# Seven places for six expert pieces in a streamed mixture-of-experts layer, with each 2 MB load split in two

### Which function is being tuned?

```python
def _moe(xt, w_router, b_router, w_up_gate, b_up_gate, w_down, b_down):
    logits = (xt @ w_router + b_router).astype(jnp.float32)
    top_vals, top_idx = lax.top_k(logits, TOP_K)
    gates = jax.nn.softmax(top_vals, axis=-1)
    ...
    def expert_block(args):
        xb, e = args
        hgu = xb @ w_up_gate[e] + b_up_gate[e]          # 1024 x 2048: 8 MB
        x_glu = jnp.minimum(hgu[:, :D_EXPERT], SWIGLU_LIMIT)
        x_lin = jnp.clip(hgu[:, D_EXPERT:], -SWIGLU_LIMIT, SWIGLU_LIMIT)
        hact = x_glu * jax.nn.sigmoid(SWIGLU_ALPHA * x_glu) * (x_lin + 1.0)
        return hact @ w_down[e] + b_down[e]              # 1024 x 1024: 4 MB
    ...
    return jnp.zeros((t, d), xt.dtype).at[slot_tok].add(ys * slot_gate[:, None].astype(xt.dtype))
```

### Which lines change?

A seventh place of 2 MB is made from two stretches of SBUF that are free during the loop (ODD_UP). Piece 2 of odd experts goes there, piece 2 of even experts stays in the ring, so that two of them can be held at once. Piece 2 of expert 1 is loaded during the attention part, once the retention mask has been used. Up to expert 20 the queue then loads, in the place where it loaded piece 2 of the next expert, piece 2 of the expert after it; expert 21 loads its other five pieces; from expert 22 the pieces come in order again, piece 2 without a wait. Each load of 2 MB becomes two of 1 MB (8 KB instead of 16 KB in a row for each partition), and TensorE waits for each half on a semaphore of its own; w_used is still signalled for a whole piece. To free the stretches, some scratch tiles move, and a normalised copy of the activations on VectorE is made only in the branch for experts with over 64 tokens. Some semaphores are shared, to make room for the new ones.

```diff
 EXPERT_SLOT = (4, 6, 8, 10, 0, 2)
+TWICE = 2
+IN_ORDER = 21
...
-        return 16 * (before + (ROUNDS if number[key] >= late and s in EXPERT_SLOT else 0))
+        return 16 * (before + (ROUNDS if number[key] >= late else 0))
...
-        landed = {s: ctx.enter_context(nc.semaphore(f"landed{s}")) for s in sorted({*range(RAW), *EXPERT_SLOT})}
+        landed = {s: ctx.enter_context(nc.semaphore(f"landed{s}")) for s in range(RING)}
+        landed_odd = [ctx.enter_context(nc.semaphore(f"landed_odd{k}")) for k in range(2)]
...
+        YSQ = area(19456, 1024)
+        X1SQ = area(14336, 1024)
...
+        ODD_UP = (area(2048, SLOT), cst[:, C_DM:C_DM + SLOT])
...
-            def expert_load(e, j):
+            def expert_load(e, j, first=None):
+
+                up, down = (w_up, w_down_e) if first is None else (w_up[first::2], w_down_e[first::2])
                 if j < UPS:
-                    src = w_up[e, j * 256:(j + 1) * 256, :].rearrange("(p k) n -> p (k n)", p=P)
+                    src = up[e, j * 256:(j + 1) * 256, :].rearrange("(p h k) n -> p h (k n)", p=P, h=2)
                 else:
-                    src = w_down_e[e, (j - UPS) * 512:(j - UPS + 1) * 512, :].rearrange("(p k) n -> p (k n)", p=P)
-                sp.dma_start(slots2(EXPERT_SLOT[j]), src).then_inc(landed[EXPERT_SLOT[j]], 16)
+                    src = down[e, (j - UPS) * 512:(j - UPS + 1) * 512, :].rearrange("(p h k) n -> p h (k n)", p=P, h=2)
+                for h in range(2):
+                    sp.dma_start(slot(EXPERT_SLOT[j] + h), src[:, h, :]).then_inc(landed[EXPERT_SLOT[j] + h], 16)
...
             for j in FIRST_EXPERT[0:2]:
                 first_expert(j)
-            for key in keys[RAW + EARLY_RAW:late]:
+            def odd_expert_load(e, first=None):
+
+                src = (w_up[e] if first is None else w_up[first::2][e])[TWICE * 256:(TWICE + 1) * 256, :].rearrange("(p k) n -> p k n", p=P)
+                for k in range(2):
+                    sp.dma_start(ODD_UP[k], src[:, k, :]).then_inc(landed_odd[k], 16)
+
+            for key in keys[RAW + EARLY_RAW:number["router"]]:
+                load(key)
+            sp.wait_ge(sem("ret_w"), NH)
+            odd_expert_load(1)
+            for key in keys[number["router"]:late]:
                 load(key)
             for j in FIRST_EXPERT[2:]:
                 first_expert(j)
-            with sp.Fori(1, E) as e:
-                expert_loads(e, e)
+
+            def twice_load(i, first):
+
+                if first % 2:
+                    odd_expert_load(i, first)
+                else:
+                    expert_load(i, TWICE, first)
+
+            def next_loads(i, first, early):
+
+                for j in range(PER_EXPERT):
+                    if j == TWICE and not early:
+                        twice_load(i, first)
+                        continue
+                    sp.wait_ge(sem("w_used"), i * (2 * PER_EXPERT) + (first * PER_EXPERT + before_experts - PER_EXPERT + j + 1))
+                    if j == TWICE:
+                        twice_load(i, first + 1)
+                    else:
+                        expert_load(i, j, first)
+
+            with sp.Fori(0, IN_ORDER // 2) as i:
+                next_loads(i, 1, True)
+                next_loads(i, 2, True)
+            for j in range(PER_EXPERT):
+                if j != TWICE:
+                    sp.wait_ge(sem("w_used"), (IN_ORDER - 1) * PER_EXPERT + (before_experts + j + 1))
+                    expert_load(IN_ORDER, j)
+            with sp.Fori(0, (E - IN_ORDER) // 2) as i:
+                next_loads(i, IN_ORDER + 1, False)
+                next_loads(i, IN_ORDER + 2, False)
...
-            def up_chunk(turn, c, x):
+            def up_chunk(turn, c, x, pair=None, odd=False):
+
                 j, k = divmod(c, 2)
                 s = EXPERT_SLOT[j]
-                if k == 0:
-                    pe.wait_ge(landed[s], turn * 16 + 16 * (slot_fills(s) + 1))
                 w = slot(s + k)
+                if j != TWICE:
+                    pe.wait_ge(landed[s + k], turn * 16 + 16 * (slot_fills(s + k) + 1))
+                elif odd:
+                    w = ODD_UP[k]
+                    pe.wait_ge(landed_odd[k], pair * 16 + 16)
+                else:
+                    pe.wait_ge(landed[s + k], pair * 16 + 16 * (slot_fills(s + k) + 1))
...
             def down(turn):
                 for j in range(2):
                     s = EXPERT_SLOT[UPS + j]
-                    pe.wait_ge(landed[s], turn * 16 + 16 * (slot_fills(s) + 1))
                     w = slots2(s).rearrange("p (k n) -> p k n", k=4)
                     for k in range(4):
+                        if k % 2 == 0:
+                            pe.wait_ge(landed[s + k // 2], turn * 16 + 16 * (slot_fills(s + k // 2) + 1))
...
-                        up_chunk(e, c, x[:, c * 256 + q * CAP:c * 256 + (q + 1) * CAP])
+                        up_chunk(e, c, x[:, c * 256 + q * CAP:c * 256 + (q + 1) * CAP], i * GROUP + u // 2, u % 2 == 1)
...
-            for tb in range(NTB):
-                link(ts(XN[:, tb * D:(tb + 1) * D], X[:, tb * D:(tb + 1) * D], stat[:, 6 + tb:7 + tb], None, ALU.mult))
-            dve.wait_ge(sem("flags"), 1)
...
+                dve.wait_ge(sem("w_used"), before_experts + PER_EXPERT * E)
+                for tb in range(NTB):
+                    ts(XN[:, tb * D:(tb + 1) * D], X[:, tb * D:(tb + 1) * D], stat[:, 6 + tb:7 + tb], None,
+                       ALU.mult).then_inc(sem("xn_low"), 1)
+                dve.wait_ge(sem("xn_low"), 2 + NTB)
```

More of the change, by code:

```diff
@@ L207, in build_program @@
         names = ("consts consts_late vecs gains x_in0 x_in1 late_in yb_mid yb_sq ret_gate post_in w_used dve_step act_step vecT_ps vecT "
-                 "rms xn xnT_ps xnT_high xnT w_high w_low yt_high ybT_high pT_high attT_high p_norm attn_out first_rows sb_z_read proj_sb head_sq head_sd "
+                 "rms xn xnT_ps xnT_high xnT w_high w_low yt_high ybT_high attT_high p_norm attn_out first_rows sb_z_read proj_sb head_sq head_sd "
                  "qkT_ps qkT sb_z first_low sb_l sb_m sb_tail sb_t sb_e sb_pv yt trig_r trig "
                  "qk_scaled ret_s ret_w ret_y yb ybT_ps ybT x1 "
-                 "logitT logit_ps neg_max ex mask pos_ps flags gates gT_ps gT "
+                 "logitT route_ps neg_max ex mask flags gates gT "
                  "xn_high xn_low bias_high bias_low onehot weighted sel gathered spread x_slots glu sig h_done hT_ps hT sT_slots y_slots scattered "
                  "ov_onehot ov_gathered ov_x ov_glu ov_sig ov_h ov_hT_ps ov_hT ov_y pass_end "
-                 "x2 pT_ps pT side_rows side_sb ple_gate x3 dtT dt_ps dt_abs dt_sp a_exp adt cum_ps cum_done kv_sb q_sb conv silu_c "
+                 "x2 pT side_sb ple_gate x3 dtT dt_ps dt_abs dt_sp a_exp adt cum_ps cum_done kv_sb q_sb conv silu_c "
                  "qk2 qk2T_ps qk2T s_ps s_max p_exp pT2_ps pT2 o_ps attT gate2 "
@@ L488, in _ @@
                             sp.wait_ge(sem("w_used"), (p * E + e) * PER_EXPERT + (before_experts + PER_EXPERT * E))
-                            for s in EXPERT_SLOT:
+                            for s in range(RING):
                                 sp.sem_inc(landed[s], 16)
@@ L501, in _ @@
                     sp.wait_ge(sem("w_used"), before_experts + PER_EXPERT * (E - 1) + j + 1)
-                    sp.sem_inc(landed[s], 16 * (PASSES - 1) * E)
+                    for h in range(2):
+                        sp.sem_inc(landed[s + h], 16 * (PASSES - 1) * E)
                     for key in keys[late:late + RAW]:
@@ L805, in _ @@
                                               t3(PIN, 2)[:, tb, kc * P:(kc + 1) * P], ident)
-            ins.then_inc(sem("pT_ps"), 1)
+            ins.then_inc(sem("ybT_ps"), 1)
             takes("ybT", -2)
@@ L824, in _ @@
             narrow_rows("router", 3)
-            side(0, 1, 1).then_inc(sem("side_rows"), 1)
+            side(0, 1, 1).then_inc(sem("route_ps"), 1)
             pe.wait_ge(sem("logitT"), 1)
-            narrow_transposes(LGT, 3, "logit_ps")
+            narrow_transposes(LGT, 3, "route_ps")
             side(1, 0, 2)
@@ L837, in _ @@
             nc.tensor.matmul(PS[:, 5, 2 * E:3 * E], cc(C_ONE), m[:, 0, :], start=True, stop=False)
-            nc.tensor.matmul(PS[:, 5, 2 * E:3 * E], cc(C_ONE), m[:, 1, :], start=False, stop=True).then_inc(sem("pos_ps"), 1)
+            nc.tensor.matmul(PS[:, 5, 2 * E:3 * E], cc(C_ONE), m[:, 1, :], start=False, stop=True).then_inc(sem("route_ps"), 1)
             nc.tensor.matmul(PS[:, 3, :], SEL, BUP[:, 0:512], start=True, stop=False, skip_group_check=True)
@@ L844, in _ @@
                                            start=True, stop=True)
-            ins.then_inc(sem("gT_ps"), 1)
+            ins.then_inc(sem("route_ps"), 1)
             def gather_round(q, bank=6):
@@ L975, in _ @@
                             for c in range(KC):
-                                up_chunk(t + E, c, XG[0][:, c * CAP:(c + 1) * CAP])
```

(23 more changed lines are left out.)

### What does the profiler show before the change?

How to read it: one execution, slowest core, us unless ns; L and a number is a source line. 1 busy time by engine, 2 the same in 40 slices (tenths; PEclk the granted TensorE clock), 3 DMA queues, 4 the chain that set the end, 5 groups by cost and what they waited for, 6 DMA issues and landing times.

```text
span 1585.5 us, 18634 instructions
## 1 busy us (share of the span) xinstructions
PE 1463.1 (92%) x7492; PEld 827.2 (52%) x7493; DVE 474.4 (30%) x852; ACT 421.8 (27%) x553; POOL 457.0 (29%) x356
## 2 busy tenths in 40 slices
PE   8999999999999888899888989989899998999998
PEld 7887433333333333333233333333698766799986
DVE  6536411111111111111111111111567485323211
ACT  6354301011011010011010010011745764443332
POOL 6836000000000000000000000001688654789994
PEclk9999999999999999999999999999999999999999
DMA  9533999999999999999999999999565332545540
GB/s 349 195 114 98 379 429 429 426 429 426 427 427 428 428 428 428 425 428 429 428 427 427 426 428 429 427 427 395 167 196 177 106 107 93 193 140 186 187 160 27
DMA packets 91174, 502.31 MB, mean 317 GB/s; under 512 B 7835, under 2 KB 38163, under 8 KB 66387
## 3 DMA queue, kind: packets, MB, share of 16 engines
q1 hardware_dynamic: 89600, 498.71, 77.9%
q10 hardware_dynamic: 1491, 2.36, 0.5%
HBM read 500.00 MB, written 1.05 MB: 316 GB/s over the span
## 4 chain that ended last, share of the span: by engine, by line
PE 58%; DMA 30%; DVE 6%; ACT 3%; issue 2%; POOL 1%; SPq 0%; DVEq 0%; ACTq 0%
DMA ring<-in_w_up_gate 29%; PE PS L883 17%; PE PS L524 9%; PE PS L525 9%; PE PS L526 9%; PE PS L901 7%; PE PS L852 1%; PE PS L890 1%; ACT w_high L1271 1%; DVE arena L1985 1%; DVE arena L1982 1%; DVE arena L1980 1%; POOL w_low L2328 1%; ACT arena L1427 1%; PE PS L873 0%
## 5 line engine op out<-in xcount | busy, mean ns | idle before, releaser
L2328 POOL TENSOR_TENSOR w_low<-ring,w_high 128x512 fp32r<-128x512 f32 (+1 forms) x352 | 456.8, 1335 | 1107.4 <-ACT w_high L1271 1106.7
L883 PE MATMUL PS<-ring,arena 128*64 128x512 f32 x2048 | 460.0, 602 | 30.2 <-DMA ring<-in_w_up_gate 30.2
L883 PEld LDWEIGHTS PS<-ring,arena 128*64 128x64 f32 x2048 | 143.1, 138 | 330.6 <-issue 273.3
L901 PE MATMUL PS<-ring,arena 128*64 128x512 f32 x1024 | 238.7, 621 | 28.1 <-ACT arena L1427 28.1
L1418 ACT ACTIVATE arena<-arena 128x512 f32<-128x512 f32 x32 | 20.2, 631 | 765.9 <-DVE arena L1979 765.9
L1271 ACT ACTIVATE w_high<-ring 128x2048 fp32r<-128x2048 f32 (+1 forms) x89 | 166.5, 1882 | 118.0 <-PE PS L526 95.4
L901 PEld LDWEIGHTS PS<-ring,arena 128*64 128x64 f32 x1024 | 76.0, 142 | 168.7 <-issue 168.7
L1979 DVE TENSOR_SCALAR arena<-PS 128x512 f32<-128x512 f32 x32 | 22.1, 692 | 465.3 <-PE PS L883 465.3
L524 PE MATMUL PS<-w_high,XNT_h 128*128 128x512 f32 (+1 forms) x336 | 135.4, 403 | 5.6 <-DVE XNT_l L1692 4.6
L524 PE MATMUL PS<-XNT_h,w_high 128*128 128x256 f32 (+1 forms) x464 | 131.2, 283 | 2.2 <-DVE XNT_l L1675 1.3
L525 PE MATMUL PS<-w_low,XNT_h 128*128 128x512 f32 (+1 forms) x336 | 131.5, 391 | 0.0
(11 more groups left out here) (369 smaller groups left out, 1419.4 us busy)
## 6 DMA issues: line engine op xcount, KB each, us to landing
ring<-in_w_up_gate SPq DMA_DIRECT2D x128, 2048.0 KB, 23.6
ring<-in_w_down SPq DMA_DIRECT2D x64, 2048.0 KB, 22.2
ring<-in_w_in SPq DMA_DIRECT2D x35, 1024.0 KB, 5.6
ring<-in_w_gate_up SPq DMA_DIRECT2D x22, 1024.0 KB, 5.1
ring<-in_w_down SPq DMA_DIRECT2D x11, 1024.0 KB, 4.9
ring<-in_w_out SPq DMA_DIRECT2D x8, 1024.0 KB, 5.0
ring<-in_w_ple_gate SPq DMA_DIRECT2D x4, 1024.0 KB, 22.0
ring<-in_w_ssd_proj SPq DMA_DIRECT2D x4, 1024.0 KB, 5.1
```

Of the source, the lines that this page charges most:

```text
L883: ins = nc.tensor.matmul(PS[64 * (n % 2):64 * (n % 2) + 64, 4 + n // 2, :], x, w[:, n * 512:(n + 1) * 512], start=False, stop=c == KC - 1, ...
L901: ins = nc.tensor.matmul(PS[64 * n:64 * n + 64, 7, :], lhs, w[:, k, n * 512:(n + 1) * 512], start=(j, k) == (0, 0), stop=(j, k) == (1, 3))
L2328: ins = nc.gpsimd.tensor_tensor(LOW[raw_slot(key)][:, at], slot(raw_slot(key))[:, at], HIGH[m % BUF][:, at].bitcast(F32), ALU.subtract)
```

### What were the times without the change?

| | |
|---|---|
| time, median of 3 runs | 1588.12 us (1585.39 to 1588.26) |
| profiled execution: its time, its span | 1587.33 us, 1585.5 us |
| busy: TensorE, VectorE, GpSimd, ScalarE | 1463.1, 474.4, 457.0, 421.8 us |
| mean granted TensorE clock | 0.984 of full speed |
| read from device memory | 500.00 MB, 316 GB/s over the span |
| loads of expert pieces | 128 and 64, of 2048 KB, median 23.6 and 22.2 us from issue to landing |
| TensorE's up matmuls (L883) | 460.0 us busy; 30.2 us idle ahead of them, behind the loads of w_up_gate |

### Did it help?

Change in run time: +0.58%.

The changed kernel takes 1596.21 us (median of 7 runs, 1593.52 to 1596.70), against 1587.70 us for the kernel before, timed beside it (median of 7). The ratio is 1.0058, 95% interval 1.0045 to 1.0070: slower by 8.5 us, where 6 us less were forecast.

What follows compares the result with a forecast made beforehand. The prediction took the expert loop to be bound by DMA transfers at 428 GB/s. Gains of 4.9 us (extra place) and 1.8 us (halves), less 1 us (shorter rows), made about 6 us: 1582 us, 8 times in 10 between 1577 and 1590.

Steps and rivals of the forecast that it cites:

- the extra place: Stream of the expert loop: 2 MB move into an earlier stretch with DMA engines busy 0.21 of the time, gaining 4.9 us once.
- the wait for halves: End of the loop, last up piece of expert 31: only the second chunk is left after the last landing, 1.8 us less.
- the shorter rows: Weight stream of the loop: 8 KB rows instead of 16 KB lose 0.1% of the rate, 1 us of 930.
- What bounds the loop: Expert loop: transfers set the pace at 428 GB/s, 29.4 us per expert; TensorE has about 1 us per expert to spare.
- The sum: Whole kernel: 4.9 + 1.8 - 1, about 6 us faster, with the part behind the loop shifting along.
- the rival that the forecast named last: Expert loop: shorter rows cost 1.5% of the stream, loop 14 us longer, time 1595 us; any slower result had chance 0.14.

### Why was the prediction wrong?

The forecast was 1582 us, 6 us faster than before: 4.9 us gained by the extra place, 1.8 us by the wait for halves, 1 us lost to the shorter rows. The kernel came out 8.5 us slower.

**The main cause.** The kernel is slower because cutting each 2 MB load by columns halves the row that a DMA packet carries, from 16 KB to 8 KB, and the expert loop has nothing but the rate of that stream as its limit. In 800 us of the loop the stream moved 336.85 MB instead of 342.00, 1.5% less (421 GB/s after 428). About 190 pieces of 2,097,152 bytes, 398 MB, are streamed from 154 us on: 932 us at the old rate, 946 us at the new, so by this estimate the rows cost 14 us. With the extra place kept, one load of 2 MB made of 8 KB rows also ran at 421 GB/s and took 1595.23 us; two loads of 1 MB made of 16 KB rows ran at 427 GB/s and took 1583.36 us. One load of 2 MB made of 16 KB rows took 1582.85 us, 12.4 us less than with 8 KB rows, and its last up piece landed 13.1 us earlier (1086.67 against 1099.77); the rate gives 13 us for the 176 of 192 pieces that differ.

The Trainium skill, "DMA: Bandwidth & Descriptors", under "Why small descriptors are slow (HBM only)", names a fixed overhead for each packet, and says that gathering descriptors into packets is only worth it at 256 bytes or less. The first agrees in kind with the 11.7 ns more that two 8 KB rows take than one of 16 KB. The second, carried over to rows, would have let one expect nothing at 8 KB; the runs show 1.5% of a saturated stream.

**What bounds the loop: right.** The forecast took it that the transfers set the pace and TensorE has about 1 us to spare for each expert. The DMA engines stayed busy throughout in all five kernels, and the time followed the rate of the stream.

**The extra place: right in kind, its size shown only roughly.** The forecast put 4.9 us on it, the time of one piece in the stream, to be moved early while the DMA engines were busy 0.21 of the time. The load was issued at 127.96 us and moved between 130 and 160 us, where they had been busy 0.41 of the time; it still fitted in (190 GB/s instead of 124, 2.0 MB more in 30 us), as these rows of before and after show:

```profile
130.00:160.00 30.00, 28.93 (x146) 23.19 (x145) 19.25 (x25) 11.55 (x21) 13.64 (x13) 1.00 0.41 124
```

```profile
130.00:160.00 30.00, 28.94 (x147) 23.09 (x145) 19.24 (x25) 11.74 (x22) 13.39 (x13) 1.00 0.56 190
```

With the place and the order but whole pieces, the kernel went from 1586.38 to 1582.85 us, 3.5 us, with an interval of 1.3 to 4.4. The 16 of 192 pieces that still came in 8 KB rows cost about 16/192 x 14 = 1.2 us of that, which leaves 3.7 us to expect. That 3.5 lies so near is in part luck. In its profiled execution the last up piece landed 2.7 us earlier than before (1086.67 against 1089.34), and TensorE lost 1.7 us of this because it multiplied the piece in 5.35 us, at a lower clock, instead of 3.65. VectorE's first step behind the loop then began 1.1 us earlier (1107.59 against 1108.72). That the profiled spans still are 4.3 us apart (1581.2 and 1585.5) comes from the second block, where the kernel before ran two stretches at a lower clock.

**The wait for halves: right in the loop, mostly out of sight behind it.** The forecast was that only one chunk, 1.8 us, is left to multiply once the last up piece has landed. In the changed kernel the last half landed at 1100.09 us and the scatter behind the up matmuls began at 1101.96. With one load of 8 KB rows and one wait the whole piece landed at 1099.77 and the scatter began at 1103.35. So the halves save 3.58 - 1.87 = 1.7 us there. But behind the loop the kernel with halves waits for GpSimd's part of the next weights, and these come by the same stream: GpSimd began at 1114.64 us with halves and at 1114.38 without. The two profiled spans end 0.8 us apart (1591.7 and 1592.5). The two kernels took 1.0058 and 1.0065 of the time before, with intervals that overlap; from the times no gain can be told.

**The shorter rows: the step that failed.** The forecast set their cost at 0.1%, 1 us, where 1.5%, 14 us, was measured. It read its figure from loads in 4 KB rows, "423 to 437 GB/s in their full slices", in a view of 12 us of the kernel before in 40 slices. Those were the best slices of one burst. The other burst in the same view reads 382, 382, 423, 423, 396, 437, 410. All 13 full slices, busy to at least 90% (423, 437, 423, 437, 437, 410 and these seven), have a mean of 417, 2.6% below 428. A slice of 0.3 us holds about 31 packets of 4 KB over all engines, so one packet more or less is 3% of it, as much as was to be measured. Taken whole, 2.6% for three more packets in each 16 KB would have given 0.9% for one more, 8 us, and with it a forecast of about no change. The packet times were in the same trace: 46, 84, 159 and 614 ns for 1, 2, 4 and 16 KB give 4 x 159 = 636 ns for 16 KB in 4 KB rows, 3.6% more than 614; a third of that, for one cut more instead of three, is 1.2%, 11 us.

**The sum.** With that term measured it is 14 - 4.9 - 1.8, about 7.5 us slower, and 8.5 us were measured (7.1 to 11.1 by the interval). The interval is too wide to tell whether the 1.8 us of the halves belong in the sum. This is the rival that the forecast named last (rows that cost 1.5% of the stream, 1595 us).

### What carries over to other kernels?

Where a saturated stream sets the time, a load is cut so that the rows keep their length: the division by partitions cost nothing measurable, the division by columns 1.5%. A finer wait is worth at most the work behind the last landing, here under 2 us, while a cost for each packet is paid over the whole stream, so even a per cent of the rate has to be measured from sustained loads or from the time of single packets, and not from the best slices of a short burst.

### What did the hardware show besides?

The end of the loop depends on TensorE's clock, too. In the kernel with whole pieces TensorE idled 2.12 us ahead of the last up piece, at full clock before and during the wait, and then ran the piece at a mean granted clock of 0.52, close to the lower of its two levels (1.2 of 2.4 GHz):

```profile
1086.67 5.35 PE L934 MATMUL PS<-ring,arena 128*64 128x512 f32 x16 [2.12 <-DMA ring<-in_w_up_gate]
```

```profile
1084.60:1086.60 2.00, 0.00 (x0) 0.00 (x0) 0.00 (x0) 0.00 (x0) 0.00 (x0) 1.00 1.02 434
1086.70:1088.50 1.80, 1.80 (x6) 0.58 (x8) 0.00 (x0) 0.00 (x0) 0.00 (x0) 0.52 0.97 406
```

The same matmuls took 3.65 us in the kernel before, behind a wait of 1.24 us:

```profile
1089.34 3.65 PE L883 MATMUL PS<-ring,arena 128*64 128x512 f32 x16 [1.24 <-DMA ring<-in_w_up_gate]
```

With waits of 0.22 and 0.55 us for the two halves, the down matmuls that follow stayed at full clock in the changed kernel; they took 7.09 us, and 8.78 us with one load of 8 KB rows, where the wait had been 1.78 us:

```profile
1106.57 7.09 PE L957 MATMUL PS<-ring,arena 128*64 128x512 f32 x32 [0.87 <-ACT arena L1483]
```

```profile
1099.77 3.65 PE L934 MATMUL PS<-ring,arena 128*64 128x512 f32 x16 [1.78 <-DMA ring<-in_w_up_gate]
1103.35 1.99 PE L960 MATMUL PS<-arena 64*128 64x512 f32 x8
...
1107.96 8.78 PE L953 MATMUL PS<-ring,arena 128*64 128x512 f32 x32 [0.87 <-ACT arena L1479]
```

The length of the wait does not settle it. One expert earlier in the changed kernel, behind the same wait of 0.55 us, the down matmuls took 8.78 us:

```profile
1070.06 1.94 PE L938 MATMUL PS<-ring,arena 128*64 128x512 f32 x8 [0.55 <-DMA ring<-in_w_up_gate]
...
1076.54 8.78 PE L957 MATMUL PS<-ring,arena 128*64 128x512 f32 x32 [0.87 <-ACT arena L1483]
```

And in the kernel before, up matmuls behind waits of 2.09 and 2.08 us ran at a mean granted clock of 1.00 and 0.59:

```profile
941.90:943.60 1.70, 1.64 (x8) 0.63 (x10) 0.00 (x0) 0.00 (x0) 0.00 (x0) 1.00 0.97 414
972.00:973.70 1.70, 1.68 (x6) 0.60 (x8) 0.00 (x0) 0.00 (x0) 0.00 (x0) 0.59 0.95 405
```

The clock also moves the end of a profiled span. In the second block the kernel before ran two stretches at a lower mean granted clock, 0.79 and 0.84, which the changed kernel ran at 1.00; the changed kernel's delay is about 1.6 us smaller behind each of them. First the kernel before, then the changed one:

```profile
1304.00:1312.00 8.00, 6.58 (x19) 3.33 (x19) 4.92 (x13) 3.46 (x7) 0.00 (x0) 0.79 0.00 1
1330.00:1336.00 6.00, 3.58 (x16) 2.77 (x15) 5.96 (x18) 6.00 (x18) 5.00 (x4) 0.84 0.46 164
```

```profile
1313.40:1321.40 8.00, 6.58 (x34) 4.38 (x33) 6.25 (x15) 5.04 (x8) 0.83 (x1) 1.00 0.00 0
1338.00:1344.00 6.00, 3.58 (x19) 2.83 (x18) 5.92 (x18) 6.00 (x18) 5.01 (x4) 1.00 0.46 154
```

The kernel with whole pieces and the one with one load of 8 KB rows ran both stretches at 1.00, the one with two loads of 16 KB rows at 0.79 and 0.83, so this does not go with the split or with the place. These are single executions: how often each kernel meets the lower clock is not shown.
